# Seven products in place of eight block products in the down projection, on one Trainium2 core

## The chip, the core and the metric

The kernel runs on one core of a Trainium2 chip. The metric is the device time of one execution in microseconds (us). Names of the engines in the profile: PE is TensorE (matmuls), PEld its weight loads, DVE is VectorE, ACT is ScalarE, POOL is GpSimd, SP is SyncE, which here issues the transfers of weights.

## The reference, cut to what matters

Two layers of a transformer-like trunk on 512 tokens of width 1024, all in float32. A layer has a mixing part (projection, attention and gated position mixing, output projection), which the change leaves alone but for names and buffers, and an MLP part:

```python
    for l in range(DEPTH):                       # DEPTH = 2
        h = rms_norm(x, norm_mix[l])
        ...
        x = x + jnp.concatenate([att, sgu], axis=-1) @ w_o[l]
        h = rms_norm(x, norm_ffn[l])             # (512, 1024)
        x = x + jnp.square(jax.nn.relu(h @ w_up[l])) @ w_down[l]   # w_up (1024, 4096), w_down (4096, 1024)
    return rms_norm(x, norm_final)
```

## The kernel before, in words

**Three matmuls for one.** Every operand of a large product is kept as a high part (a fast 32-bit format, float32r) and a low part (what the rounding left). `three` issues high times low, high times high and low times high into one PSUM bank. Each is 128x128 stationary by 512 moving columns.

**Weight groups.** All weights arrive as 128x1024 tiles ("groups", 512 KB), in the order in which TensorE uses them. SP loads group n into `raw` (four slots) once the low part of group n-4 has been made. ACT's `high(n)` copies it to `whi`, which waits for group n-4 to have been used (`w_used`), and GpSimd then makes `wlo` = raw - whi (L277). All low parts but the very first are made by GpSimd; `LOW_BY_DVE` names the one that VectorE makes. `whi` and `wlo` have four slots each.

**A quarter.** The MLP's hidden width of 4096 goes in four quarters of 1024, so there are eight quarters in both layers. A quarter begins with the up phase: eight groups, 24 matmuls each, group m giving 128 hidden channels for all 512 tokens in its own PSUM bank. Behind each group VectorE takes the bank with a max against 0 into `z` (`rectified`), ACT squares it into `pp` and copies it to the high part `ahi`, and VectorE subtracts for the low part `alo` (`hidden_low`, L995). VectorE's order puts the low part of group m-1 behind the max of group m. The down phase follows: eight groups of 24 matmuls, four for each half of the output columns, with four banks (one for each 128 tokens) per half. VectorE adds each finished bank to `xt` (`add`, L971). In quarter 3 the second half goes tile by tile, so that norm and transposes (`turn`) of the next stage follow each tile.

**What orders the work.** Each engine runs its own list in program order, held together by counting semaphores. A late instruction holds up everything behind it on its engine. TensorE's list is strict as well: up groups 0 to 7, then the down groups.

## Time and profile before

| | us |
|---|---|
| median of 3 runs | 1012.36 (1010.86 to 1012.49) |
| the profiled execution, whole | 1011.46 |
| its span, first to last instruction | 1009.6 |
| TensorE busy in the span | 997.3 |
| VectorE, ScalarE, GpSimd busy | 320.6, 377.2, 422.1 |

The whole time and the span of the profiled execution differ by 1.9 us, which lies outside the instructions. Busy time of an engine is the union of its instructions, so TensorE's 997.3 us says that it had something in flight nearly all the time. The rows below come from that execution; times in the timeline are from the start of the span.

### The profile page before, as it was taken

The page shows a single profiled execution, that of the slowest core. Times are in us where ns is not written, and L with a number is a line of the kernel's source. Part 1 is how long each engine was busy: PE and PEld are TensorE (multiplying, and loading weights), DVE is VectorE, ACT ScalarE, POOL GpSimd, SP SyncE. Part 2 cuts the span into 40 slices and gives each one's busy share as a digit, 9 for nine tenths or more (in the row PEclk, how much of TensorE's full clock was granted, in tenths as well). Part 3 has the DMA queues.
Part 4 walks back from the last instruction along what each step waited for, and adds up shares of the span by engine and source line. Part 5 has one row for each costly group of instructions (what it writes and reads, how often), then busy time and mean ns, then how long its engine had stood idle before and what let it go on. Part 6 is the DMA issues. An engine that isn't in the chain of part 4 may idle for free.

```text
span 1009.6 us, 11616 instructions
## 1 busy us (share of the span) xinstructions
PE 997.3 (99%) x4820; PEld 826.8 (82%) x4820; DVE 320.6 (32%) x468; ACT 377.2 (37%) x620; POOL 422.1 (42%) x177
## 2 busy tenths in 40 slices
PE   8999999999999999999999999999999999999997
PEld 5788789888888888888887888898888888888886
DVE  5575434221221222122338752422112212212223
ACT  5556425421431332233255663443124224323322
POOL 2554225444444444344246334254444444443440
PEclk9999999999999999999999999999999999999999
DMA  8332112332222222322134212132323222223212
GB/s 291 106 112 84 63 63 89 120 125 84 105 101 87 105 94 93 105 90 99 63 110 146 84 64 83 44 125 104 124 85 104 98 90 105 90 98 105 86 40 83
DMA packets 28819, 99.64 MB, mean 99 GB/s; under 512 B 4320, under 2 KB 4448, under 8 KB 28768
## 3 DMA queue, kind: packets, MB, share of 16 engines
q1 hardware_dynamic: 28176, 97.79, 28.0%
q10 hardware_dynamic: 592, 1.12, 0.3%
q8 instruction: 38, 0.62, 0.2%
q14 instruction: 13, 0.11, 0.0%
HBM read 96.80 MB, written 2.10 MB: 98 GB/s over the span
## 4 chain that ended last, share of the span: by engine, by line
PE 97%; ACT 1%; POOL 1%; DVE 0%; issue 0%; DVEq 0%; ACTq 0%
PE bank L286 15%; PE bank L289 15%; PE bank L287 15%; PE bank L288 15%; PE bank L290 15%; PE bank L291 15%; PE bank L315 1%; PE bank L457 1%; PE bank L389 1%; POOL wlo L277 1%; PE bank L424 1%; PE bank L434 1%; PE bank L415 1%; ACT whi L547 0%; ACT L613 0%; ACT pp L613 0%
## 5 line engine op out<-in xcount | busy, mean ns | idle before, releaser
L277 POOL TENSOR_TENSOR wlo<-raw,whi 128x1024 fp32r<-128x1024 f32 x171 | 421.8, 2470 | 562.5 <-ACT whi L547 562.5
L547 ACT ACTIVATE whi<-raw 128x1024 fp32r<-128x1024 f32 x172 | 181.3, 1058 | 495.2 <-PE bank L288 266.4
L289 PE MATMUL bank<-xhi,wlo 128*128 128x512 f32 (+1 forms) x720 | 271.9, 378 | 2.5 <-POOL wlo L277 2.5
L291 PE MATMUL bank<-xlo,whi 128*128 128x512 f32 (+1 forms) x720 | 270.2, 375 | 0.0
L290 PE MATMUL bank<-xhi,whi 128*128 128x512 f32 (+1 forms) x720 | 270.1, 375 | 0.0
L286 PE MATMUL bank<-wlo,ahi 128*128 128x512 f32 x640 | 249.8, 390 | 0.0
L288 PE MATMUL bank<-whi,alo 128*128 128x512 f32 x640 | 249.1, 389 | 0.0
L287 PE MATMUL bank<-whi,ahi 128*128 128x512 f32 x640 | 249.1, 389 | 0.0
L289 PEld LDWEIGHTS bank<-xhi,wlo 128*128 128x128 f32 x720 | 135.6, 188 | 28.0 <-issue 3.7
L291 PEld LDWEIGHTS bank<-xlo,whi 128*128 128x128 f32 x720 | 135.6, 188 | 24.5
L290 PEld LDWEIGHTS bank<-xhi,whi 128*128 128x128 f32 x720 | 135.6, 188 | 23.7
L971 DVE TENSOR_TENSOR xt<-bank,xt 128x512 f32<-128x512 f32 x80 | 55.3, 692 | 313.3 <-PE bank L288 313.3
L286 PEld LDWEIGHTS bank<-wlo,ahi 128*128 128x128 f32 x640 | 120.2, 188 | 25.6 <-issue 0.8
L288 PEld LDWEIGHTS bank<-whi,alo 128*128 128x128 f32 x640 | 120.2, 188 | 24.9
L287 PEld LDWEIGHTS bank<-whi,ahi 128*128 128x128 f32 x640 | 120.2, 188 | 24.6
L990 DVE TENSOR_SCALAR z<-bank 128x512 f32<-128x512 f32 x64 | 44.3, 692 | 264.0 <-PE bank L291 264.0
L995 DVE TENSOR_TENSOR alo<-pp,ahi 128x512 fp32r<-128x512 f32 x64 | 52.8, 825 | 8.3 <-ACT ahi L737 8.3
L737 ACT CAST ahi<-pp 128x512 fp32r<-128x512 f32 x64 | 39.8, 622 | 2.0
L733 ACT ACTIVATE pp<-z 128x512 f32<-128x512 f32 x64 | 39.3, 615 | 0.0
L558 ACT ACTIVATE gv<-xt 128x1024 f32<-128x1024 f32 x20 | 21.3, 1067 | 34.8 <-DVE xt L971 31.9
L568 ACT CAST xhi<-bank 128x512 fp32r<-128x512 f32 x32 | 17.1, 590 | 42.6 <-PE bank L315 42.6
L626 ACT ACTIVATE band<-band,negmax 128x128 f32<-128x128 f32 x64 | 24.8, 388 | 11.6 <-DVE negmax L863 11.6
(80 smaller groups left out, 478.9 us busy)
## 6 DMA issues: line engine op xcount, KB each, us to landing
raw<-weights_in SPq DMA_DIRECT2D x172, 512.0 KB, 3.2
xt<-x_in SPq DMA_DIRECT2D x4, 512.0 KB, 8.2
gbc<-gains_in SPq DMA_DIRECT2D x4, 512.0 KB, 4.2
out_t<-band SPq DMA_DIRECT2D x3, 512.0 KB, 2.6
gbc<-gains_in ACTq DMA_DIRECT2D x1, 512.0 KB, 6.7
bias<-alibi_in ACTq DMA_DIRECT2D x1, 512.0 KB, 8.7
wst<-ws_in SPq DMA_DIRECT2D x2, 256.0 KB, 6.1
bsb<-bs_in SPq DMA_DIRECT2D x4, 128.0 KB, 5.9
```

The source lines that it names most:

```text
L277: pool.tensor_tensor(wlo[:, n % SLOTS, :], raw[:, n % SLOTS, :], whi[:, n % SLOTS, :], ALU.subtract) \
L286: pe.matmul(o, hi[:, tokens], wlo[:, s, wc], start=first, stop=False)
L287: pe.matmul(o, hi[:, tokens], whi[:, s, wc], start=False, stop=False)
L288: return pe.matmul(o, lo[:, tokens], whi[:, s, wc], start=False, stop=last)
L289: pe.matmul(o, wlo[:, s, wc], hi[:, tokens], start=first, stop=False)
L290: pe.matmul(o, whi[:, s, wc], hi[:, tokens], start=False, stop=False)
L291: return pe.matmul(o, whi[:, s, wc], lo[:, tokens], start=False, stop=last)
L547: act.activation(whi[:, n % SLOTS, :], raw[:, n % SLOTS, :], ACT.Copy).then_inc(whi_ready, 1)
L737: act.copy(ahi[:, m, :], pp[:, m % 2, :]).then_inc(hid_hi, 1)
L971: dve.tensor_tensor(xt[:, t, cols], bank(l, b + t)[:, :], xt[:, t, cols], ALU.add).then_inc(x_added, 1)
L990: dve.tensor_scalar(z[:, m % 2, :], bank(l, 4 + m if m < 4 else m - 4)[:, :], 0.0, None, ALU.max) \
L995: dve.tensor_tensor(alo[:, m, :], pp[:, m % 2, :], ahi[:, m, :], ALU.subtract).then_inc(hid_lo, 1)
```

## The change

In each quarter the down projection is taken as one 2x2 block product: hidden H (tokens in two halves of 256 by hidden channels in two halves of 512) times W (hidden channels in two halves by output columns in two halves of 512). Eight block products become seven, of sums and differences of blocks (Strassen's scheme). The hidden blocks are A11, A12, A21, A22, and the sums of them are `hid`'s F1, F2, F5, F6, F7. The weight blocks are B11, B12, B21, B22.

- A product takes two weight groups, and a group now serves 12 matmuls. Fourteen groups in a down phase replace eight: two each for M3, M4, M2, M1, M6, M5, M7 in that order. The transfers stay eight groups a phase (`load_block`). M2 and M5 use B11 and B22 as they land. For the other five VectorE sums two raw groups first (`sum_w3` and so on, ten instructions of 128x1024), and ACT's `high` waits for the sum.
- VectorE makes the low parts of the groups of M1 and M6, four of the fourteen (`low`). GpSimd makes the other ten and those of the eight up groups.
- The up groups come in pairs (j, j+4), one pair for each 128 rows of the four hidden blocks. For each pair ACT squares both groups, then copies A11 and A22 to their high parts (128x512). VectorE subtracts for their low parts, makes the five sums (128x256 each), ACT copies these (128x1280), and VectorE subtracts again (128x1280). All of it is one block in VectorE's list (`factors`).
- A product's result is added to or subtracted from one or two blocks of `xt`: 24 instructions of 128x512 in a phase, where there were eight (`add_product`).
- The raw slots grow from four to ten, and arrays of the mixing part share their memory with those of the MLP. In quarter 3, M5 and M7 go by halves of their tokens (`last_products`), with a norm and a transpose after each half product, and the token tiles come in the order 2, 3, 0, 1. The matmuls that warm TensorE read `pp`, filled by a memset of 128x1024 in place of 128x512.

```diff
+
+A12, A11, A22, F1, F2, F5, F6, F7, A21 = range(9)
+FACTORS = 7
+
+
+M3, M4, M2, M1, M6, M5, M7 = range(7)
+PRODUCTS = ((A11, 0, ((0, 1, 1), (1, 1, 1))), (A22, 1, ((0, 0, 1), (1, 0, 1))), (F2, 2, ((1, 0, 1), (1, 1, -1))),
+            (F1, 0, ((0, 0, 1), (1, 1, 1))), (F6, 1, ((1, 1, 1),)), (F5, 2, ((0, 1, 1), (0, 0, -1))),
+            (F7, 0, ((0, 0, 1),)))
+
+
+RAW_SLOTS = 10
+B11, B12, B21, B22 = range(4)
+BLOCK_SLOT = (0, 4, 2, 8)
+PRODUCT_SLOT = (6, 2, 0, 0, 4, 8, 6)
+PRODUCT_BLOCK = (None, None, B11, None, None, B22, None)
+
+SUMS = (M3, M4, M6, M1, M7)
-LOW_BY_DVE = (0,)
+LOW_BY_DVE = (0,) + tuple(nth(l, down_pos(q, r, g))
+                          for l in range(DEPTH) for q in range(QUARTERS) for r in (M1, M6) for g in range(2))
...
+            def load_up(l, q, i):
+                if q == 0 and i < 4:
+                    wait_low(sp, nth(l, MLP_POS - 4 + i))
+                elif q == 0:
+                    sp.wait_ge(w_used, nth(l, wo_pos(1, 3)) + 1)
+                elif i < 4:
+                    sp.wait_ge(weights_summed, summed_weights(l, q - 1, M7, i % 2))
+                    if i < 2:
+                        wait_low(sp, nth(l, down_pos(q - 1, M1, i)))
+                else:
+                    wait_low(sp, nth(l, down_pos(q - 1, M6 if i < 6 else M7, i % 2)))
+                load(l * LAYER_ROWS + MLP_POS + q * QUARTER_ROWS + i, i)
+
+            def load_block(l, q, b, g):
+                if b != B22:
+                    wait_low(sp, nth(l, up_pos(q, BLOCK_SLOT[b] + g)))
+                elif q == 0:
+                    sp.wait_ge(w_used, nth(l, wo_pos(1, 3)) + 1)
+                else:
+                    wait_low(sp, nth(l, down_pos(q - 1, M5, g)))
+                load(l * LAYER_ROWS + MLP_POS + q * QUARTER_ROWS + KC + 2 * b + g, BLOCK_SLOT[b] + g)
...
+            def product_step(l, q, r, j, k):
+
+                f = PRODUCTS[r][0]
+                return three(bank(l, down_bank(q, r, k))[:, :], fhi[:, f - A11, j, :], flo[:, f - A11, j, :],
+                             nth(l, down_pos(q, r, j // 2)), slice((j % 2) * 512, (j % 2 + 1) * 512), tok(k),
+                             j == 0, j == PAIRS - 1, True)
+
...
+            def product(l, q, r):
+
+                for j in range(PAIRS):
+                    if j % 2 == 0:
+                        wait_low(pe, nth(l, down_pos(q, r, j // 2)))
+                    if r in (M3, M2):
+                        pe.wait_ge(hid_lo, ((l * QUARTERS + q) * PAIRS + j) * 2 + (2 if r == M2 else 1))
+                    for k in range(2):
+                        if j == 0:
+                            product_banks(l, q, r, k)
+                        mm = product_step(l, q, r, j, k)
+                        if k == 0 and j == PAIRS - 1:
+                            mm.then_inc(tile_done, 1)
+                    if j % 2:
+                        mm.then_inc(w_used, 1)
+
+            def last_products(l, q, after):
+
+                for k in range(2):
+                    for r in (M5, M7):
+                        product_banks(l, q, r, k)
+                        for j in range(PAIRS):
+                            if k == 0 and j % 2 == 0:
+                                wait_low(pe, nth(l, down_pos(q, r, j // 2)))
+                            mm = product_step(l, q, r, j, k)
+                            if k == 0 and j == PAIRS - 1:
+                                mm.then_inc(tile_done, 1)
+                            if k == 1 and j % 2:
+                                mm.then_inc(w_used, 1)
+                        after(2 * k + r - M5)
 
             def project(l, pos, before_chunk=None):
                 fm = pos - K_POS
@@ -376,6 +570,7 @@
...
                 for q in range(QUARTERS):
-                    for m in range(3 if q == 0 else 0, KC):
-                        up(l, q, m).then_inc(w_used, 1)
-                    pos = lambda h, g: down_pos(q, h, g)
-                    pe.wait_ge(relu_ready, l * (QUARTERS * KC) + q * KC + 4)
-                    halves(l, 1 + q, 0, PLAIN_PAIRS, pos, ahi, alo, ready_hidden(l, q))
-                    pe.wait_ge(relu_ready, l * (QUARTERS * KC) + q * KC + KC)
+                    for i in range(3 if q == 0 else 0, KC):
+                        up(l, q, i).then_inc(w_used, 1)
+                    for r in (M3, M4, M2, M1, M6):
...
-                def hidden_square(q, m):
-                    i = l * (QUARTERS * KC) + q * KC + m
-                    act.wait_ge(relu_ready, i + 1)
-                    if m >= 2:
-                        act.wait_ge(hid_lo, i - 1)
-                    act.activation(pp[:, m % 2, :], z[:, m % 2, :], ACT.Square).then_inc(hid_ready, 1)
-
-                def hidden_high(q, m):
-                    act.wait_ge(hid_ready, l * (QUARTERS * KC) + q * KC + m + 1)
-                    act.copy(ahi[:, m, :], pp[:, m % 2, :]).then_inc(hid_hi, 1)
+                def hidden_square(q, i):
+
+                    c = (l * QUARTERS + q) * KC + i
+                    act.wait_ge(relu_ready, c + 1)
+                    if i % 2 == 0 and c:
+                        act.wait_ge(hid_lo, c)
+                    to = hid[:, A12:A22 + 1:A22 - A12, :] if i % 2 else hid[:, A11:A21 + 1:A21 - A11, :]
+                    act.activation(to, z[:, i % 2, :].rearrange("p (b t) -> p b t", b=2), ACT.Square) \
+                        .then_inc(hid_ready, 1)
+
+                def hidden_high(q, j):
+                    act.wait_ge(hid_ready, (l * QUARTERS + q) * KC + 2 * j + 2)
+                    act.copy(fhi[:, 0:F1 - A11, j, :], hid[:, A11:F1, :]).then_inc(hid_hi, 1)
+
+                def factors_high(q, j):
+                    act.wait_ge(factors_ready, (l * QUARTERS + q) * PAIRS + j + 1)
+                    act.copy(fhi[:, F1 - A11:, j, :], hid[:, F1:A21, :]).then_inc(hid_hi, 1)
 
                 for q in range(QUARTERS):
-                    for m in range(KC):
-                        hi(up_pos(q, m) + 4)
-                        hidden_square(q, m)
-                        hidden_high(q, m)
-                    for g in range(4):
-                        hi(down_pos(q, 0, g) + 4)
-                    if q < QUARTERS - 1:
-                        for g in range(4):
-                            hi(down_pos(q, 1, g) + 4)
...
+                def rectified(q, i):
+                    c = (l * QUARTERS + q) * KC + i
+                    dve.wait_ge(w_used, nth(l, up_pos(q, i)) + 1)
+                    if i >= 2:
+                        dve.wait_ge(hid_ready, c - 1)
+                    dve.tensor_scalar(z[:, i % 2, :], bank(l, up_bank(q, i))[:, :], 0.0, None, ALU.max) \
+                        .then_inc(relu_ready, 1)
+
+                def factors(q, j):
+
+                    c = (l * QUARTERS + q) * PAIRS + j
+                    dve.wait_ge(hid_hi, 2 * c + 1)
+                    dve.tensor_tensor(flo[:, 0:F1 - A11, j, :], hid[:, A11:F1, :], fhi[:, 0:F1 - A11, j, :],
+                                      ALU.subtract).then_inc(hid_lo, 1)
+                    dve.tensor_tensor(hid[:, F2, :], hid[:, A21, :], hid[:, A22, :], ALU.add)
+                    dve.tensor_tensor(hid[:, F1, :], hid[:, A11, :], hid[:, A22, :], ALU.add)
+                    dve.tensor_tensor(hid[:, F6, :], hid[:, A21, :], hid[:, A11, :], ALU.subtract)
+                    dve.tensor_tensor(hid[:, F5, :], hid[:, A11, :], hid[:, A12, :], ALU.add)
+                    dve.tensor_tensor(hid[:, F7, :], hid[:, A12, :], hid[:, A22, :], ALU.subtract)                         .then_inc(factors_ready, 1)
+                    dve.wait_ge(hid_hi, 2 * c + 2)
+                    dve.tensor_tensor(flo[:, F1 - A11:, j, :], hid[:, F1:A21, :], fhi[:, F1 - A11:, j, :],
+                                      ALU.subtract).then_inc(hid_lo, 1)
...
+                def sum_weights(r, g, a, b, op):
+                    dve.tensor_tensor(raw_at(PRODUCT_SLOT[r] + g), raw_at(a + g), raw_at(b + g), op)                         .then_inc(weights_summed, 1)
+
+                def sum_w3(q, g):
+                    block_landed(q, B22, g)
+                    block_landed(q, B12, g)
+                    wait_low(dve, nth(l, up_pos(q, PRODUCT_SLOT[M3] + g)))
+                    sum_weights(M3, g, BLOCK_SLOT[B12], BLOCK_SLOT[B22], ALU.subtract)
+
+                def sum_w4(q, g):
+                    block_landed(q, B11, g)
+                    block_landed(q, B21, g)
+                    sum_weights(M4, g, BLOCK_SLOT[B21], BLOCK_SLOT[B11], ALU.subtract)
+
+                def sum_w6(g):
+                    sum_weights(M6, g, BLOCK_SLOT[B11], BLOCK_SLOT[B12], ALU.add)
+
+                def sum_w1(q, g):
+                    wait_low(dve, nth(l, down_pos(q, M2, g)))
+                    sum_weights(M1, g, BLOCK_SLOT[B11], BLOCK_SLOT[B22], ALU.add)
+
+                def sum_w7(q, g):
+
+                    wait_low(dve, nth(l, down_pos(q, M3, g)))
+                    dve.wait_ge(weights_summed, summed_weights(l, q, M1, g))
+                    sum_weights(M7, g, PRODUCT_SLOT[M4], PRODUCT_SLOT[M1], ALU.add)
+
+                def add_product(q, r, k):
+
+                    if k == 0:
+                        dve.wait_ge(tile_done, tiled_down(l, q, r))
+                    else:
+                        dve.wait_ge(w_used, nth(l, down_pos(q, r, 1)) + 1)
+                    for row, col, sign in PRODUCTS[r][2]:
+                        before = [(p, i) for p in range(r) for i, at in enumerate(PRODUCTS[p][2]) if at[:2] == (row, col)]
+                        if before:
+                            p, i = before[-1]
+                            dve.wait_ge(x_added, added_down(l, q, p, k) - adds_of(p) + i + 1)
+                        block = xt[:, 2 * row + k, col * 512:(col + 1) * 512]
+                        dve.tensor_tensor(block, block, bank(l, down_bank(q, r, k))[:, :],
+                                          ALU.add if sign > 0 else ALU.subtract).then_inc(x_added, 1)
...
+                for q in range(QUARTERS):
+                    for j in range(2):
+                        rectified(q, 2 * j)
+                        rectified(q, 2 * j + 1)
+                        factors(q, j)
+                    sum_w3(q, 0)
+                    sum_w3(q, 1)
+                    sum_w4(q, 0)
+                    sum_w4(q, 1)
+                    rectified(q, 4)
+                    rectified(q, 5)
+                    factors(q, 2)
+                    sum_w6(0)
+                    rectified(q, 6)
+                    sum_w6(1)
+                    rectified(q, 7)
+                    factors(q, 3)
+                    add_product(q, M3, 0)
+                    add_product(q, M3, 1)
+                    sum_w1(q, 0)
+                    sum_w1(q, 1)
+                    add_product(q, M4, 0)
+                    add_product(q, M4, 1)
+                    low(nth(l, down_pos(q, M1, 0)))
+                    low(nth(l, down_pos(q, M1, 1)))
+                    add_product(q, M2, 0)
+                    add_product(q, M2, 1)
+                    low(nth(l, down_pos(q, M6, 0)))
+                    low(nth(l, down_pos(q, M6, 1)))
+                    sum_w7(q, 0)
+                    sum_w7(q, 1)
+                    add_product(q, M1, 0)
+                    add_product(q, M1, 1)
+                    if q < QUARTERS - 1:
+                        for r in (M6, M5, M7):
+                            add_product(q, r, 0)
+                            add_product(q, r, 1)
+
...
+                norm = 2 * l + 2
+                for i in range(NT):
+                    if i < 2:
+                        add_product(QUARTERS - 1, M6, i)
+                    else:
+                        add_product(QUARTERS - 1, M5, i - 2)
+                        add_product(QUARTERS - 1, M7, i - 2)
+                    if l < DEPTH - 1:
+                        if i:
+                            turned_low(norm, i - 1)
...
```

## Rows read from the trace of the kernel before

**Rows 1.** The page: busy time of each engine, share of the span, instructions.
```profile
PE 997.3 (99%) x4820; PEld 826.8 (82%) x4820; DVE 320.6 (32%) x468; ACT 377.2 (37%) x620; POOL 422.1 (42%) x177
```

**Rows 2.** The page: the chain that ended last, by engine.
```profile
PE 97%; ACT 1%; POOL 1%; DVE 0%; issue 0%; DVEq 0%; ACTq 0%
```

**Rows 3.** TensorE's waits: line, what it waited for, us, times, longest.
```profile
PE bank L289 <- POOL wlo L277: 2.5, 2, 1.3
```

**Rows 4.** Windows of one quarter, up and down: each engine's busy us (instructions), clock, DMA.
```profile
335.01:378.53 43.52, 43.52 (x193) 36.04 (x192) 9.13 (x15) 16.48 (x22) 19.19 (x8) 1.00 0.28 97
378.53:422.05 43.52, 43.52 (x193) 36.04 (x192) 7.96 (x11) 9.62 (x10) 19.20 (x8) 1.00 0.29 96
```

**Rows 5.** Timeline of TensorE, two matmuls in sequence: start, us, line.
```profile
341.16 0.39 PE L290 MATMUL bank<-xhi,whi 128*128 128x512 f32 x1
341.38 0.39 PE L291 MATMUL bank<-xlo,whi 128*128 128x512 f32 x1
```

**Rows 6.** Instructions by line and shape: count, busy us, mean ns, idle before.
```profile
L971 DVE TENSOR_TENSOR xt<-bank,xt 128x512 f32<-128x512 f32 x80 | 55.3, 692 | 313.3 <-PE bank L288 313.3
L995 DVE TENSOR_TENSOR alo<-pp,ahi 128x512 fp32r<-128x512 f32 x64 | 52.8, 825 | 8.3 <-ACT ahi L737 8.3
...
L779 DVE TENSOR_TENSOR wlo<-raw,whi 128x1024 fp32r<-128x1024 f32 x1 | 1.2, 1225 | 0.5 <-ACT whi L547 0.5
L547 ACT ACTIVATE whi<-raw 128x1024 fp32r<-128x1024 f32 x172 | 181.3, 1058 | 495.2 <-PE bank L288 266.4 <-PE bank L291 227.7 <-DMA raw<-weights_in 1.1
L737 ACT CAST ahi<-pp 128x512 fp32r<-128x512 f32 x64 | 39.8, 622 | 2.0
...
L277 POOL TENSOR_TENSOR wlo<-raw,whi 128x1024 fp32r<-128x1024 f32 x171 | 421.8, 2470 | 562.5 <-ACT whi L547 562.5
```

**Rows 7.** Timeline of VectorE: two instructions back to back, twice.
```profile
345.89 0.69 DVE L990 TENSOR_SCALAR z<-bank 128x512 f32<-128x512 f32 x1 [4.75 <-PE bank L291]
346.50 0.68 DVE L995 TENSOR_TENSOR alo<-pp,ahi 128x512 fp32r<-128x512 f32 x1
...
558.88 0.29 DVE L851 SCALAR_TENSOR_TENSOR band<-bank,bias 128x128 f32<-128x128 f32 x1 [0.41 <-PE bank L389]
559.08 0.55 DVE L854 SCALAR_TENSOR_TENSOR band<-bank,bias 128x384 f32<-128x384 f32 x1
```

**Rows 8.** Timelines of ACT, GpSimd and VectorE behind the last up group of a quarter.
```profile
378.59 1.06 ACT L547 ACTIVATE whi<-raw 128x1024 fp32r<-128x1024 f32 x1 [3.21 <-PE bank L291]
379.55 0.62 ACT L733 ACTIVATE pp<-z 128x512 f32<-128x512 f32 x1
...
379.73 2.40 POOL L277 TENSOR_TENSOR wlo<-raw,whi 128x1024 fp32r<-128x1024 f32 x1 [3.04 <-ACT whi L547]
...
380.85 1.82 DVE L995 TENSOR_TENSOR alo<-pp,ahi 128x512 fp32r<-128x512 f32 x1 [1.04 <-ACT ahi L737]
```

**Rows 9.** Timelines of VectorE and GpSimd in the mixing part.
```profile
53.72 2.50 DVE L840 TENSOR_TENSOR gv<-gv,grstd 128x512 f32<-128x512 f32 x1
...
53.27 2.40 POOL L277 TENSOR_TENSOR wlo<-raw,whi 128x1024 fp32r<-128x1024 f32 x1 [3.88 <-ACT whi L547]
```

**Rows 10.** The same timelines where VectorE began first.
```profile
155.03 1.28 DVE L766 SCALAR_TENSOR_TENSOR band<-xt,rr,gbc 128x1024 f32<-128x1024 f32 x1
...
155.77 2.79 POOL L277 TENSOR_TENSOR wlo<-raw,whi 128x1024 fp32r<-128x1024 f32 x1 [17.55 <-ACT whi L547]
```

**Rows 11.** The same timelines, with a PSUM operand on VectorE's side.
```profile
309.17 0.69 DVE L971 TENSOR_TENSOR xt<-bank,xt 128x512 f32<-128x512 f32 x1 [13.53 <-PE bank L288]
...
309.01 2.41 POOL L277 TENSOR_TENSOR wlo<-raw,whi 128x1024 fp32r<-128x1024 f32 x1 [3.04 <-ACT whi L547]
```

**Rows 12.** DMA issues: KB each, median us to landing.
```profile
raw<-weights_in SPq DMA_DIRECT2D x172, 512.0 KB, 3.2
```

**Rows 13.** Windows at the end of the kernel, columns as in rows 4.
```profile
1004.00:1005.00 1.00, 0.00 (x0) 0.00 (x0) 0.00 (x0) 1.00 (x2) 0.00 (x0) 1.00 0.00 0
1005.00:1006.00 1.00, 0.00 (x0) 0.00 (x0) 0.41 (x2) 0.42 (x3) 0.00 (x0) 0.76 0.00 0
```

More of the change, by code:

```diff
@@ new lines, in block_loads, with summed_weights, order, adds_of @@
+def block_loads(l, q, b, g):
+    slot = BLOCK_SLOT[b] + g
+    return loads(l, slot) + MIX_LOADS[slot] + (q + 1) * QUARTER_LOADS[slot]
+def summed_weights(l, q, r, g):
+    return ((l * QUARTERS + q) * len(SUMS) + SUMS.index(r)) * 2 + g + 1
+def order(norm):
+    return (2, 3, 0, 1) if norm and norm % 2 == 0 else (0, 1, 2, 3)
+def adds_of(r):
+    return len(PRODUCTS[r][2])
+ADDS_DOWN = 2 * sum(adds_of(r) for r in range(len(PRODUCTS)))
+ADDS = 2 * NT + QUARTERS * ADDS_DOWN
+TILED = 2 * (NT - 1) + QUARTERS * len(PRODUCTS)
@@ new lines, in added, with added_down, tiled, tiled_down @@
+def added(l, h, t):
+    return l * ADDS + h * NT + t + 1
+def added_down(l, q, r, k):
+    i = 2 * sum(adds_of(p) for p in range(r)) + (k + 1) * adds_of(r)
+    if q == QUARTERS - 1 and r == M5:
+        i += k * adds_of(M7)
+    elif q == QUARTERS - 1 and r == M7:
+        i -= (1 - k) * adds_of(M5)
+    return l * ADDS + 2 * NT + q * ADDS_DOWN + i
+def tiled(l, h, t):
+    return l * TILED + h * (NT - 1) + t + 1
+def tiled_down(l, q, r):
+    return l * TILED + 2 * (NT - 1) + q * len(PRODUCTS) + r + 1
@@ L246, in _ @@
             load_x(1)
-            load(0)
+            load_mix(0, 0)
             load_x(2)
-            load(1)
+            load_mix(0, 1)
             load_x(3)
             for l in range(DEPTH):
-                for pos in range(2 if l == 0 else 0, PER_LAYER):
-                    load(nth(l, pos))
+                for pos in range(2 if l == 0 else 0, MLP_POS):
+                    load_mix(l, pos)
                     if pos == K_POS:
@@ new lines, in _ @@
+                for q in range(QUARTERS):
+                    for j in range(2):
[34 more added lines that the diff above has]
+                            add_product(q, r, 1)
```

412 lines of the change are left out of this document (226 added, 186 removed).

## The prediction

> **What bounds the kernel now.** I read the busy shares first [rows 1], then the chain that ended last [rows 2]: TensorE is busy 997.3 of 1009.6 us and makes 97% of the chain. Its waits for other engines [rows 3] are a few us in all. The windows of one quarter [rows 4] show the steady state: 43.52 us for the up phase and as much for the down phase, each filled by 192 matmuls, so one takes 43.52/192 = 0.2267 us, which the starts of two in sequence confirm [rows 5]. A quarter is 87.04 us and the granted clock is full. So the time falls by whatever matmuls fall away, as long as nothing else comes to hold TensorE. The same windows show what is free: VectorE 17.1 us busy, ACT 26.1, GpSimd 38.4 of 87.04.
>
> **One resource that no busy share shows.** A subtraction with two SBUF inputs on VectorE takes 0.68 us alone [rows 7], but 0.83 in the mean [rows 6]. Behind the last up group [rows 8] it starts at 380.85 under a GpSimd subtraction that ends at 379.73 + 2.40 = 382.13, and ends at 382.67, 0.54 behind that. In the mixing part [rows 9] one starts at 53.72 and ends at 56.22, again 0.55 behind the GpSimd instruction's end at 55.67. The other way round [rows 10], GpSimd starts at 155.77 under a VectorE instruction that ends at 156.31, and takes 2.79 in place of 2.40. With a PSUM operand VectorE isn't held [rows 11]: 0.69 us in the middle of a GpSimd instruction. So the two engines take turns, whole instructions long, whenever VectorE has two SBUF inputs. I call that the port. The Trainium skill says the same (SBUF — State Buffer, section "SBUF: two separate sides"): the pair is an exclusive lock, held for the whole instruction by whoever starts first. That rule speaks against this change, which puts nearly all of its added VectorE work on that side; the trace agrees, by 0.54 us behind the holder's end.
>
> **What falls away.** A down phase has 14 groups of 12 matmuls, 168 for 192. 24 x 0.2267 = 5.44 us a quarter, 43.5 us in eight. A quarter without stalls would be 81.6 us.
>
> **What comes on.** Back to back, VectorE's starts are 0.61 us apart for 512 elements, 0.20 for 128 [rows 7]; at 0.08 less than its length of 1.225 us [rows 6] a 1024-element one takes 1.15. From these points, 256 elements take 0.34 and 1280 take 1.41 (estimates along that line). Per quarter:
> - port: `factors` 4 x (0.61 + 5 x 0.34 + 1.41) = 14.9; weight sums 10 x 1.15 = 11.5; low parts 4 x 1.15 = 4.6; in all 31.0 on VectorE, where 8 x 0.61 = 4.9 were. GpSimd 18 x 2.40 = 43.2 (16 x 2.40 before). Together 74.2 of 81.6 us: 91%, from 50%.
> - off the port: eight maxima (4.9, as before) and 24 additions, 24 x 0.61 = 14.6 for 8 x 0.69.
> - ACT: 22 copies `whi` at 1.06 [rows 6], eight squares at 0.62, four copies of 512 at 0.62 and four of 1280 at 1.28 (along 0.622 for 512 and 1.058 for 1024): 36 us, not a bound in itself.
>
> Nothing of this touches TensorE unless it is late, so I lay a quarter out in order, zero at its first up matmul. Up group i is done at 5.44(i+1). Handing on costs 0.03 to 0.08 each time; `whi`, the square and the copy behind a group end 1.0, 1.6 and 2.3 us after its completion [rows 8].
>
> **The up phase.** Pair 0 is due at 10.88 and VectorE ends `factors` at 19.6, before group 3 is due at 21.76: no debt yet. Pair 1: copy at 24.05, but GpSimd makes a low part from 22.95 to 25.35, so the first subtraction ends at 25.9, the five sums at 27.65, ACT's copy at 29.0, the second subtraction at 30.5. Then come four weight sums, 4 x 1.15, and the low part of M3's first group takes the port between them (2.4): 37.5. The maxima of groups 4 and 5, due at 27.2 and 32.6, are taken at 37.5 to 38.7. ACT is held too: its list has M3's second `whi` between the two squares, so the pair's copy ends at 40.9. GpSimd has the port until 42.2; first subtraction 42.75, sums 44.5, copy 45.85, second subtraction 47.35. M4's first low part (waiting since 46.9) has the port to 49.75, a weight sum to 50.9, then group 6's max, another sum and group 7's max end at 53.25. Square, copy, subtraction: 55.3.
>
> **The down phase.** M3 is due at 43.52 and works through its four 128-row steps at 1.36 us each. The fourth needs pair 3's low part: due 47.6, there at 55.3. **Stall 1: 7.7 us.** M3 ends at 56.7, M4 at 62.1. M2 needs `factors` of pair 3 done and its own weights. In VectorE's five sums M4's second low part takes the port (to 58.3), so ACT's copy ends at 60.9, M2's `whi` behind it at 61.9, the second subtraction at 62.4, and GpSimd's low part runs from there to 64.85. **Stall 2: 2.75.** Meanwhile VectorE adds M3 (four, 2.45); M2's second low part keeps the port to 67.2, M1's two weight sums end at 69.5, and in its list four additions of M4 come before the low part of M1, which it makes itself: 73.05. M2 ended at 70.3. **Stall 3: 2.75.** M1 runs to 78.5. The low parts of M6 alternate with those of M5: 77.7 on VectorE, 80.1 GpSimd, 81.2 VectorE, just when M6's second group is due (78.5 + 2.72). M6 to 83.95, M5 to 89.4; M7's weight sums wait behind the port to 85.85, its low parts are there at 88.3 and 90.65, due 89.4 and 92.1. M7 ends at 94.8. The next quarter's first group (load after 84.7, 3.2 us to land [rows 12]) has its low part at 93.0. Loads are otherwise early: B12 may go from group 5's low part at 14.5, and is summed from 30.5 on.
>
> A quarter so takes 81.6 + 7.7 + 2.75 + 2.75 = 94.8 us, +7.8 on 87.04; eight of them +62.4.
>
> **The ends of the phases.** In quarter 0 the first three up groups complete 2.72 us apart, so pair 0's work reaches into pair 1: about 1.8 more, twice. In quarter 3, M7's first half follows M5's first half after 2.72 us instead of 5.44 and finds its low parts late (due 86.7, there 88.3; 89.7 against 90.65): 2.6, twice. In layer 0 norms and transposes come every 2.72 us, while VectorE's and ACT's part of one (addition 0.69, square and root 1.5, norm 1.4) and what lies between needs about 4.2: 2.5 more, once. The memset costs up to 0.5 at the start; I take 0.4. Together 3.6 + 5.2 + 2.5 + 0.4 = 11.7.
>
> Sum against the profiled execution: 1011.5 + 62.4 + 11.7 = 1085.6. The median of the runs shown lies 0.9 above it, so I forecast **1086 us**. Its own range is 1055 to 1108: the turn in which the port is taken can move stall 1 by one GpSimd instruction (2.4) and stalls 2 and 3 by half of that, some 3 to 4 a quarter at the low end and 2 to 3 at the high end.
>
> **The rivals.**
>
> *The port's waits don't reach TensorE: faster.* Without them my layout gives pair 1 at 29.3, the four sums at 33.8, pair 3's first low part at 48.1 (stall 1: 0.5), M2 no stall, and M1's low part 1.5 late. A quarter is 81.6 + 2.0 = 83.6, -3.4; eight give -27.5, with little at the ends: 985. For it: GpSimd is free for 3 us after each low part in the up phase [rows 8], and seven of eight of today's subtractions slip in there. Against it: `factors` lasts over 8 us from the group's end, longer than the 5.44 between two GpSimd instructions, so it must meet one or two each time. It decides below 5.44 us of stalls a quarter, when of 13.2 less than 41% reaches TensorE. Chance 0.13, for this and what lies between it and no gain.
>
> *The clock falls in stall 1: slower still.* After the last matmul the granted clock falls from 1.00 to a mean of 0.76 in the third microsecond [rows 13], to its lower level of 1.2 GHz in the end; stall 1 is longer than that, and stall 2 about as long. What it then costs no row shows. The lower bound is nothing, since M3's last step and M4, 30 matmuls, have the 2.75 of stall 2 behind them to be late in. The upper is all 30 at double time, 6.8 more, less the 2.75: +4.0 a quarter, +32 in all, 1118. As M4 may be late for free, I take nothing. Chance 0.15 for over 1108.
>
> **Chances.** Forecast 0.68 (1055 to 1108), clock 0.15, the port hidden or nearly 0.13, a middle of 1010 to 1055 0.04, of which little lies within 0.2%, about what a measurement of this kernel can tell from no change. That is faster 0.14, same 0.02, slower 0.84. A range of 1048 to 1114 leaves out the faster case and the clock's far end.
>
> **What would show it.** In the profile after: TensorE has 192 matmuls fewer on these lines and waits some 105 us in all, most of it for `flo` (VectorE) in the fourth step of M3, once a quarter, then for `wlo` by GpSimd at M2 and by VectorE at M1. The second subtraction of `factors` and the weight sums show means well above 1.5 and 1.2 us wherever GpSimd works. A quarter lasts 93 to 97 us. I am wrong if those means are near their bare lengths, or if `flo` of the last pair comes within 2 us of M3's fourth step; wrong by the clock if the granted clock shows half speed in M4 and M2 starts later than its weights are ready.

## The result

The changed kernel takes 1095.7 us (1095.1 to 1095.8), 1.083 times the kernel before (95% interval 1.081 to 1.085): 8.3% slower, where 1086 us was forecast. The profiled execution's span is 1093.6 us.

The page, busy times and the chain that ended last, and TensorE's waits:

```profile
PE 996.5 (91%) x4628; PEld 808.2 (74%) x4628; DVE 710.0 (65%) x870; ACT 445.3 (41%) x668; POOL 491.3 (45%) x193
...
PE 55%; DVE 28%; ACT 10%; issue 4%; POOL 2%; DVEq 0%; ACTq 0%
```
```profile
PE bank L440 <- DVE flo L1202: 58.4, 8, 8.3
PE bank L440 <- DVE wlo L983: 17.7, 8, 2.3
PE bank L440 <- POOL wlo L431: 3.2, 5, 1.1
```

Against [rows 1 to 3]: 192 matmuls fewer, and yet TensorE is busy as long; VectorE has gone from 32% to 65% and holds 28% of the chain. The eight waits for `flo` (L1202, the first subtraction of `factors`) are stall 1, once a quarter; the eight for VectorE's `wlo` are stall 3. Stall 2, M2's wait for GpSimd's `wlo`, is hardly there: 0.3 and 0.4 us in two quarters, under 0.15 in the other six.

The windows of one quarter, up and down phase, columns as in [rows 4]:

```profile
356.40:399.92 43.52, 43.52 (x193) 36.04 (x192) 24.23 (x30) 14.96 (x18) 18.95 (x8) 1.00 0.19 65
399.92:450.80 50.88, 41.33 (x170) 32.40 (x168) 43.37 (x46) 19.68 (x20) 26.37 (x11) 0.93 0.20 69
```

The up phase is what it was. The down phase takes 50.9 us for 168 matmuls that would fill 38.1. VectorE is busy 43.4 of them, and the granted clock is down to 0.93.

Inside this quarter (it begins at 356.40), VectorE's and GpSimd's timelines:

```profile
385.31 1.49 DVE L1210 TENSOR_TENSOR flo<-hid,fhi 128x1280 fp32r<-128x1280 f32 x1 [1.33 <-ACT fhi L937]
...
396.97 1.82 DVE L1202 TENSOR_TENSOR flo<-hid,fhi 128x512 fp32r<-128x512 f32 x1 [2.23 <-ACT fhi L933]
...
403.21 3.38 DVE L1217 TENSOR_TENSOR rawx<-raw,rawx 128x1024 f32<-128x1024 f32 x1
...
410.27 0.69 DVE L1202 TENSOR_TENSOR flo<-hid,fhi 128x512 fp32r<-128x512 f32 x1 [1.34 <-ACT fhi L933]
...
411.55 2.60 DVE L1206 TENSOR_TENSOR hid<-hid 128x256 f32<-128x256 f32 x1
```
```profile
402.81 2.71 POOL L431 TENSOR_TENSOR wlo<-raw,whi 128x1024 fp32r<-128x1024 f32 x1 [4.56 <-ACT whi L738]
411.27 2.59 POOL L431 TENSOR_TENSOR wlo<-raw,whi 128x1024 fp32r<-128x1024 f32 x1 [5.76 <-ACT whi L738]
```

The weight sum at 403.21 needs 1.2 us alone and takes 3.38, because it waits for the GpSimd instruction that ends at 405.52. A 256-element sum, 0.41 us alone, takes 2.60 at 411.55. M3's fourth step wants `flo` at 404.0 and has it at 410.96, 54.6 us into the quarter (forecast: 55.3).

The granted clock (the last column but two) through stall 1, windows of 2 us of the same quarter:

```profile
404.00:406.00 2.00, 0.08 (x1) 0.00 (x0) 2.00 (x1) 0.00 (x0) 1.51 (x1) 1.00 0.00 0
406.00:408.00 2.00, 0.00 (x0) 0.00 (x0) 2.00 (x3) 0.63 (x1) 0.00 (x0) 0.80 0.00 0
408.00:410.00 2.00, 0.00 (x0) 0.00 (x0) 0.93 (x2) 1.01 (x2) 0.00 (x0) 0.50 0.00 0
410.00:412.00 2.00, 0.98 (x2) 0.83 (x3) 1.73 (x4) 1.20 (x2) 0.73 (x1) 0.50 0.00 0
412.00:414.00 2.00, 2.00 (x6) 1.57 (x5) 2.00 (x1) 0.00 (x0) 1.86 (x1) 0.50 0.00 0
414.00:416.00 2.00, 2.00 (x10) 1.61 (x10) 0.82 (x3) 1.15 (x1) 0.00 (x0) 0.99 0.00 0
```

TensorE stops at 404. The mean of 0.80 between 406 and 408 puts the fall to the lower level (1.2 GHz) at about 407.2. Matmuls start again at 411, and the clock is full again from 414. Stall 3 of the quarter before shows a second fall, which the prediction didn't have:

```profile
330.00:332.00 2.00, 0.12 (x1) 0.00 (x0) 2.00 (x3) 1.76 (x2) 0.00 (x0) 1.00 0.00 0
332.00:334.00 2.00, 1.64 (x4) 1.36 (x5) 2.00 (x4) 0.00 (x0) 0.00 (x0) 0.53 0.01 4
334.00:336.00 2.00, 2.00 (x8) 1.52 (x7) 2.00 (x5) 0.00 (x0) 0.00 (x0) 0.62 0.00 0
```

### The profile page after: what moved, and what is told of

The parts are those of the page before. It is cut to its first block, busy times and chain, and to the rows that moved or that the text cites. A ratio compares the mean times of both kernels' runs of the same rounds, so it can differ in the third digit from the quotient of the medians.

```text
span 1093.6 us, 11885 instructions
## 1 busy us (share of the span) xinstructions
PE 996.5 (91%) x4628; PEld 808.2 (74%) x4628; DVE 710.0 (65%) x870; ACT 445.3 (41%) x668; POOL 491.3 (45%) x193
## 4 chain that ended last, share of the span: by engine, by line
PE 55%; DVE 28%; ACT 10%; issue 4%; POOL 2%; DVEq 0%; ACTq 0%
PE bank L440 9%; PE bank L441 8%; PE bank L442 8%; PE bank L443 8%; PE bank L445 8%; PE bank L444 8%; DVE raw L1217 7%; DVE rawx L1217 5%; DVE xt L1255 4%; DVE flo L1202 4%; ACT fhi L937 3%; DVE hid L1206 2%; ACT whi L738 2%; POOL wlo L431 2%; ACT fhi L933 1%
## 5 line engine op out<-in xcount | busy, mean ns | idle before, releaser
L431 POOL TENSOR_TENSOR wlo<-raw,whi 128x1024 fp32r<-128x1024 f32 x107 | 275.3, 2582 | 312.7 <-ACT whi L738 312.6
L431 POOL TENSOR_TENSOR wlo<-rawx,whi 128x1024 fp32r<-128x1024 f32 x80 | 215.9, 2710 | 271.6 <-ACT whi L738 271.5
L440 PE MATMUL bank<-wlo,fhi 128*128 128x512 f32 x448 | 190.7, 426 | 77.2 <-DVE flo L1202 58.4
L441 PE MATMUL bank<-whi,fhi 128*128 128x512 f32 x448 | 186.2, 416 | 0.0
L442 PE MATMUL bank<-whi,flo 128*128 128x512 f32 x448 | 185.7, 414 | 0.0
L738 ACT ACTIVATE whi<-rawx 128x1024 fp32r<-128x1024 f32 x96 | 100.6, 1056 | 173.3 <-PE bank L442 73.6
L440 PEld LDWEIGHTS bank<-wlo,fhi 128*128 128x128 f32 x448 | 90.6, 202 | 108.1 <-DVE flo L1202 61.9
L1255 DVE TENSOR_TENSOR xt<-xt,bank 128x512 f32<-128x512 f32 x192 | 119.9, 677 | 41.5 <-PE bank L442 41.0
L442 PEld LDWEIGHTS bank<-whi,flo 128*128 128x128 f32 x448 | 90.3, 202 | 22.1
L441 PEld LDWEIGHTS bank<-whi,fhi 128*128 128x128 f32 x448 | 91.1, 203 | 20.6
L1202 DVE TENSOR_TENSOR flo<-hid,fhi 128x512 fp32r<-128x512 f32 x32 | 49.4, 1543 | 55.9 <-ACT fhi L933 55.9
```

The source lines that it names most:

```text
L431: pool.tensor_tensor(wlo[:, n % SLOTS, :], raw_at(source(n)[0]), whi[:, n % SLOTS, :], ALU.subtract) \
L440: pe.matmul(o, hi[:, tokens], wlo[:, s, wc], start=first, stop=False)
L441: pe.matmul(o, hi[:, tokens], whi[:, s, wc], start=False, stop=False)
L442: return pe.matmul(o, lo[:, tokens], whi[:, s, wc], start=False, stop=last)
L738: act.activation(whi[:, n % SLOTS, :], raw_at(slot), ACT.Copy).then_inc(whi_ready, 1)
L1202: dve.tensor_tensor(flo[:, 0:F1 - A11, j, :], hid[:, A11:F1, :], fhi[:, 0:F1 - A11, j, :], ALU.subtract).then_inc(hid_lo, 1)
```

## The experiments

Diffs are against the changed kernel unless said otherwise.

### 1. The port taken out

```diff
...
-   pool.tensor_tensor(wlo[:, n % SLOTS, :], raw_at(source(n)[0]), whi[:, n % SLOTS, :], ALU.subtract)
+   pool.tensor_tensor(wlo[:, n % SLOTS, 0:64], raw_at(source(n)[0])[:, 0:64], whi[:, n % SLOTS, 0:64], ALU.subtract)
```

The other columns of three of the four `wlo` slots are set to zero once, at the start.

> The changed kernel with one thing cut: GpSimd makes the low part of only the first 64 of each group's 1024 columns (the other columns of the low part are left out), so that it holds the port for some 0.3 us a group in place of 2.4. VectorE's and ACT's lists, their order, and TensorE's work are untouched. Theory (the turns at the port delay VectorE, and that stalls TensorE): the wait of M3 for the last pair's low part falls from 7 us to under 1.5 a quarter, a quarter falls from 94 to 96 us to 84 to 86, and the whole time is 995 to 1012 us. Rival (VectorE's list is simply too long and in the wrong order, and the port adds little): M3's wait stays above 5 us and the time above 1060 us.

Measured, in two runs: 990.0 us, 0.978 of the kernel before (interval 0.976 to 0.980), 5 us below the range expected. TensorE's waits, and a weight sum's line:

```profile
PE bank L443 <- DVE flo L1205: 5.2, 8, 0.8
```
```profile
L1220 DVE TENSOR_TENSOR rawx<-raw,rawx 128x1024 f32<-128x1024 f32 x16 | 20.5, 1280 | 0.0
```

In the changed kernel this sum's mean was

```profile
L1217 DVE TENSOR_TENSOR rawx<-raw,rawx 128x1024 f32<-128x1024 f32 x16 | 36.7, 2292 | 0.0
```

Stall 1 is 0.65 us a quarter where it was 7.3, with VectorE's list in the same order; quarters take 83.7 to 83.8. A shorter low part on GpSimd also has TensorE's weights ready sooner, which helps at M2 and M1, but not at `flo`: in the quarter shown, no idle time of VectorE or ACT between 361 and 411 ends with GpSimd, only with each other or TensorE. So it is the waiting at the port that makes VectorE's list late. With GpSimd nearly off the port the seven products gain, to within 5 us of the first rival's 985.

### 2. The four low parts given back to GpSimd

```diff
-LOW_BY_DVE = (0,) + tuple(nth(l, down_pos(q, r, g))
-                          for l in range(DEPTH) for q in range(QUARTERS) for r in (M1, M6) for g in range(2))
+LOW_BY_DVE = (0,)
...
-                    low(nth(l, down_pos(q, M1, 0)))
-                    low(nth(l, down_pos(q, M1, 1)))
...
-                    low(nth(l, down_pos(q, M6, 0)))
-                    low(nth(l, down_pos(q, M6, 1)))
```

> The named part undone: GpSimd makes the low parts of all fourteen groups of a down phase, VectorE none. Theory (turns at the port): VectorE's list gets 4.6 us shorter a quarter, but the port carries 4 x 2.4 in place of 4 x 1.15, 5.0 us more, so the time moves by less than 1% either way: 1088 to 1104 us. M1's wait, now for GpSimd's low part, stays between 1.5 and 3.5 us. Rival (the four low parts on VectorE are what stalls TensorE): M1's wait goes and the time falls by 8 x 2.3 = 18 us or more, to under 1078.

Measured: 1082.9 us (1.070, interval 1.069 to 1.072), 12.9 less than the changed kernel, between the two expectations. TensorE's waits in the third quarter (from 357 to 451):

```profile
PE bank L439 <- DVE flo L1201: 7.0, 1, 7.0
PE bank L439 <- POOL wlo L430: 0.9, 2, 0.6
```

Stall 1 stays at 7.0. M1's wait of 2.3, which I expected to stay at 1.5 to 3.5, is 0.6 here and 0.6 to 1.2 in the eight quarters; only at the end of a layer's last quarter does one for a low part reach 1.6. GpSimd begins on M1's first group as soon as its high part is made, while VectorE had a second sum and four additions ahead of it. And the clock now falls once a quarter, not twice. So letting VectorE make four low parts costs 13 us here; the larger loss lies in the rest of the scheme.

### 3. Weight sums in VectorE's gaps

```diff
-SUMS = (M3, M4, M6, M1, M7)
+SUMS = (M4, M3, M6, M1, M7)
...
-                        factors(q, j)
+                        factors(q, j, None, lambda: sum_w4(q, j))      # ahead of the wait for ACT's second copy
                     sum_w3(q, 0)
                     sum_w3(q, 1)
-                    sum_w4(q, 0)
-                    sum_w4(q, 1)
                     rectified(q, 4)
                     rectified(q, 5)
-                    factors(q, 2)
-                    sum_w6(0)
+                    factors(q, 2, lambda: sum_w6(0), lambda: sum_w6(1))  # ahead of its first and second wait for ACT
                     rectified(q, 6)
-                    sum_w6(1)
```

> Nothing is added or left out; four of VectorE's weight sums are only moved. M4's two go between the five sums and the second subtraction of pairs 0 and 1, M6's two into the same place and ahead of the first subtraction of pair 2, where VectorE waits 1.3 to 2.2 us for ACT. Theory (stall 1 is VectorE's serial list, lengthened by turns at the port, and work in its gaps is free): M3's wait of 7 us falls to under 1 us; M2's grows to 1 to 2.5, M1's stays at 2 to 3; a quarter takes 87 to 89 us and the time is 1030 to 1048. Rival (the port is the bound by its load, 91% of a quarter): moving work within the quarter leaves that load, so the waits move from M3 to M2 and M1 and the time stays above 1075.

Measured: 1033.1 us (1.021, interval 1.020 to 1.023), as the theory had it, 62.6 less than the changed kernel with the same work. The waits of the quarter whose first max is at 344.8:

```profile
PE bank L440 <- DVE wlo L983: 2.2, 1, 2.2
PE bank L440 <- POOL wlo L431: 1.1, 1, 1.1
```

Stall 1 is gone, and with it the fall of the clock behind it. The port carries the same work as before, 91% of a quarter without stalls by the prediction's count, so that load isn't what made stall 1; it is what stands in VectorE's list in front of pair 3.

### 4 and 5. Where the operands lie

Both move the arrays in memory and change no instruction. The first lays the mixing part's and the MLP's arrays right behind `xlo`, the small arrays behind them. The second only adds a pad:

```diff
+        sb("pad", [P, 96])
         with ExitStack() as mixer:
```

> The same instructions in the same order; only the arrays of the mixing part and the MLP (the hidden factors' high and low parts among them) are laid out right behind the high and low parts of x, at the addresses that the output projection's operands had in the kernel before, and the small arrays behind them. In the changed kernel every matmul whose stationary operand lies in these arrays starts 0.2335 us after the last, where 0.2267 was, in the output projection too, whose instructions did not change. Theory (the place of the operands in memory costs 0.0068 us a matmul): the spacing goes back to 0.2267, 8 x 168 and 2 x 192 matmuls save 9.1 + 2.6 us less what stalls take up, and the time falls by 6 to 12 us to 1084 to 1090. Rival (the slower spacing comes from something else, the shape of the factors or load on memory by the other engines): spacing and time stay, 1094 to 1097.

> The changed kernel with 384 unused bytes a partition laid in front of the arrays of the mixing part and the MLP, nothing else. Their start moves from byte 131328 to 131712; 131328 is 256 above a multiple of 512, 131712 is 128 above one, as are all operands of the kernel before. Theory A (what counts is where an operand lies within 512 bytes): the matmuls with these stationary operands go back from 0.2335 to 0.2267 us apart, as with the arrays moved, and the time is 1089 to 1093 us. Theory B (what counts is how far up in memory they lie, over 128 KB): the spacing stays 0.2335 and the time 1094 to 1097 us.

Measured: 1091.9 us (1.079, interval 1.077 to 1.080), less of a gain than the 6 to 12 us expected, and 1091.5 us (1.079, interval 1.077 to 1.081). Matmuls of the output projection, whose code the change leaves alone, first in the changed kernel, then with the arrays moved, then with the pad:

```profile
131.28 0.40 PE L442 MATMUL bank<-whi,alo 128*128 128x512 f32 x1
131.52 0.39 PE L440 MATMUL bank<-wlo,ahi 128*128 128x512 f32 x1
131.75 0.40 PE L441 MATMUL bank<-whi,ahi 128*128 128x512 f32 x1
131.99 0.39 PE L442 MATMUL bank<-whi,alo 128*128 128x512 f32 x1
```
```profile
131.25 0.39 PE L440 MATMUL bank<-wlo,ahi 128*128 128x512 f32 x1
...
131.93 0.39 PE L440 MATMUL bank<-wlo,ahi 128*128 128x512 f32 x1
```
```profile
131.27 0.39 PE L441 MATMUL bank<-wlo,ahi 128*128 128x512 f32 x1
...
131.95 0.39 PE L441 MATMUL bank<-wlo,ahi 128*128 128x512 f32 x1
```

Three spacings are 0.71 us in the first and 0.68 in the others (two matmuls are left out of each). In the trace the slow starts are 0.229 and 0.238 us apart in turn, 0.2335 in the mean, the others 0.2267. So 0.0068 us a matmul hangs on where the operand starts: theory A, since the padded array lies higher up in memory than the slow one. Only 4 of the 11.7 us come back. While stalls set the pace, TensorE reaches them earlier and waits longer: with the arrays moved `flo` 59.3 us for 58.4, VectorE's `wlo` 18.6 for 17.7, GpSimd's 3.9 for 3.2. That is 2.5 of the 7.7 us that are missing; what becomes of the rest was not shown.

### 6. M1's low part ahead of M4's additions

```diff
                     sum_w1(q, 0)
                     sum_w1(q, 1)
+                    low(nth(l, down_pos(q, M1, 0)))
                     add_product(q, M4, 0)
+                    low(nth(l, down_pos(q, M1, 1)))
                     add_product(q, M4, 1)
-                    low(nth(l, down_pos(q, M1, 0)))
-                    low(nth(l, down_pos(q, M1, 1)))
```

> VectorE makes the low part of M1's first group ahead of M4's four additions, and that of the second between them, where both came behind all four. Nothing is added. Theory (stall 3, M1's wait of 2.2 us for VectorE's low part, is the place of that instruction in VectorE's list): the wait goes to under 0.4 us a quarter, the second fall of the clock that follows it in most quarters goes too (1.4 us), and the time falls by 16 to 29 us to 1066 to 1080. Rival (VectorE is as late with everything behind, so the wait moves on to M6 or M7): under 6 us are gained, 1089 or above.

Measured: 1095.4 us (1.083, interval 1.081 to 1.085): nothing gained, and the theory as I put it fell. M1's wait did go, but M6's two low parts, VectorE's and then GpSimd's timeline, show where it went:

```profile
430.80 5.79 DVE L983 TENSOR_TENSOR wlo<-rawx,whi 128x1024 fp32r<-128x1024 f32 x2
```
```profile
429.78 2.39 POOL L431 TENSOR_TENSOR wlo<-rawx,whi 128x1024 fp32r<-128x1024 f32 x1 [8.26 <-ACT whi L738]
432.58 2.93 POOL L431 TENSOR_TENSOR wlo<-rawx,whi 128x1024 fp32r<-128x1024 f32 x1 [0.41 <-ACT whi L738]
```

Two low parts that take 2.35 us together when nothing holds them, and 4.56 in the changed kernel, now take 5.79: with TensorE earlier, they meet GpSimd's for M5. M6 waits 2.0 us in M1's place.

### 7. Experiments 3, 4 and 6 together

> The three edits together: the four weight sums in VectorE's gaps, M1's low part ahead of M4's additions, and the arrays at the addresses with the shorter spacing. From the runs alone: sums in the gaps 1033 us; less 8 x 2.2 for M1's wait, less 1.5 in the four quarters that showed a fall of the clock behind it, less 4 to 12 for the spacing: 995 to 1006 us, 0.5 to 1.7% faster than the kernel before. Rival (the port's load of 91% comes up as the next bound once the list's order is right, and the time stays above 1012 us).

Measured: 1025.7 us (1.014, interval 1.012 to 1.015). My sum failed: what experiment 6 moved to M6 stays (2.0 to 2.4 us a quarter for VectorE's `wlo`), with 1.4 at M2. The time is the rival's, over 1012, but not its reason: experiment 12 loads the port more, since GpSimd makes M6's low parts too, and takes 1001.

### 8. Stall 1 filled with matmuls

```diff
+                    if r == M3 and j == PAIRS - 1:
+                        pe.wait_ge(relu_ready, (l * QUARTERS + q) * KC + 4)
+                        for i in range(28):
+                            pe.matmul(bank(l, down_bank(q, M4, i % 2))[:, :], ...)   # thrown away
                     if r in (M3, M2):
                         pe.wait_ge(hid_lo, ...)
```

> The changed kernel with 28 more matmuls a quarter (6.4 us) in front of M3's fourth step, into the banks that M4 begins anew, whose sums are thrown away: TensorE works through stall 1 in place of waiting. Theory (the clock falls in stall 1, but what it costs falls into M2's wait for its weights, as the prediction argued): M3's wait is under 1 us, the fall of the clock behind it goes, M2's wait for GpSimd's low part grows from under 0.5 to 1 to 2 us, and the time stays within 6 us of the changed kernel's 1095.7. Rival (the slow clock in M3 and M4 costs its full 1.6 us a quarter or more): the time falls by 12 us or more, to under 1084.

Measured: 1095.4 us (1.083, interval 1.082 to 1.085), no change. The waits in the third quarter (from 357 to 452):

```profile
PE bank L440 <- DVE wlo L988: 2.3, 1, 2.3
PE bank L440 <- POOL wlo L431: 1.7, 1, 1.7
PE bank L440 <- DVE flo L1207: 0.7, 1, 0.7
```

In the changed kernel M2's wait is 0.4 and M3's 6.9. The mean granted clock goes from 0.959 to 0.986 and buys nothing: M4 at full clock only has TensorE wait for M2's weights.

### 9 to 12. Towards a version that gains

All four have the sums in the gaps and the arrays moved. The first leaves all low parts of the down phase to GpSimd; the second also lets ACT make M2's high part sooner; the third lets VectorE make M1's, GpSimd M6's; the fourth puts both of M1's ahead of M4's additions.

```diff
# on top of experiment 3 and the moved arrays: the edit of experiment 2
-                    low(nth(l, down_pos(q, M1, 0)))
...
```

> The sums in VectorE's gaps and the arrays at the better addresses, and GpSimd makes all low parts of the down phases. Theory (in the down phase an instruction of VectorE with two SBUF inputs waits behind GpSimd and holds up its list, so its four low parts cost more than GpSimd's own): TensorE no longer waits for low parts by VectorE (2.4 us a quarter in the run with all three edits); what stays is M2's wait of 1.4 us for GpSimd, and up to 1 us more at M1. A quarter takes 84.5 to 85.5 us, the time is 1004 to 1014 us, about that of the kernel before. Rival (GpSimd, with 14 low parts of 2.4 us in some 38 us of down phase and turns at the port between, is late from M1 on): waits for GpSimd of over 3 us a quarter, and 1020 us or more.

Measured: 1017.4 us (1.006, interval 1.005 to 1.007). TensorE no longer waits for VectorE's low parts, for GpSimd's it waits 3.0 us a quarter: between the two. GpSimd makes all fourteen in a row and is late three times.

```diff
# on top of experiment 9, in ACT's list
                     hi(up_pos(q, KC - 1) + 4)
+                    hi(down_pos(q, M3, 0) + 4)      # M2's first group
                     factors_high(q, PAIRS - 1)
...
```

> As the kernel with the sums in the gaps and all low parts by GpSimd, and ACT makes the high part of M2's first group ahead of its last copy of factors, while it waits for VectorE's five sums. Theory (M2's 1.4 us are the order of ACT's list): GpSimd has the low part 1 to 2 us sooner, M2's wait falls under 0.5, and the time is 6 to 12 us under that of the kernel without it, 996 to 1006. Rival (the low part then takes the port amid the five sums or ahead of the second subtraction, and M2 waits for that one instead): within 4 us of the kernel without it.

Measured: 1020.3 us (1.008, interval 1.007 to 1.009), the rival. The low parts now take the port amid the five sums, VectorE's and GpSimd's timeline:

```profile
382.46 2.62 DVE L1209 TENSOR_TENSOR hid<-hid 128x256 f32<-128x256 f32 x1
385.01 2.62 DVE L1210 TENSOR_TENSOR hid<-hid 128x256 f32<-128x256 f32 x1
```
```profile
382.19 5.16 POOL L430 TENSOR_TENSOR wlo<-raw,whi 128x1024 fp32r<-128x1024 f32 x2 [1.29 <-ACT whi L737]
```

Two sums of 0.41 us each wait out a GpSimd instruction, and the second subtraction ends 2.2 us later in the quarter. M2's first wait is gone, but its second group waits 0.9 us, and M1 waits 1.8 for 1.3 and starts 62.8 us into the quarter as before. The 2.9 us more are in part the clock: it fell five times in this profile before the last matmul, and not once in that of experiment 9. Middle quarters with such a fall take 86.5 us, the one without it 85.9, and those of experiment 9 85.8.

```diff
# on top of experiment 7
-    for r in (M1, M6) for g in range(2))
+    for r in (M1,) for g in range(2))
...
-                    low(nth(l, down_pos(q, M6, 0)))
-                    low(nth(l, down_pos(q, M6, 1)))
```

> The three edits (sums in the gaps, M1's first low part ahead of M4's additions, the better addresses) with M6's two low parts given back to GpSimd and M1's left on VectorE. Theory (the 2.0 us wait at M6 is one low part of VectorE's waiting out GpSimd's for M5): that wait goes, 1.4 at M2 and 0.4 at M1 stay, and the time is 1004 to 1013 us. Rival (M1's own, which come right behind two weight sums, cost the same in another place): 1018 us or more.

Measured: 1012.1 us (1.0014, interval 1.0005 to 1.0023), the upper end of the theory's range. M6's wait is gone, M1's is 1.4, not the 0.4 expected. VectorE's second low part for M1 was issued 0.2 us behind GpSimd's first for M6:

```profile
395.93 3.27 DVE L983 TENSOR_TENSOR wlo<-raw,whi 128x1024 fp32r<-128x1024 f32 x1
```
```profile
395.71 8.11 POOL L431 TENSOR_TENSOR wlo<-rawx,whi 128x1024 fp32r<-128x1024 f32 x3 [4.33 <-ACT whi L738]
```

```diff
# on top of experiment 11
                     low(nth(l, down_pos(q, M1, 0)))
-                    add_product(q, M4, 0)
                     low(nth(l, down_pos(q, M1, 1)))
+                    add_product(q, M4, 0)
                     add_product(q, M4, 1)
```

> As the kernel in which VectorE makes M1's low parts alone, but both of them ahead of all four additions of M4, where the second stood between them. There the second was issued 0.2 us after GpSimd had begun M6's first, took 3.27 us in place of 1.2 and held M1 for 1.4 us a quarter. Theory (turns at the port: a start 1.2 us earlier comes before GpSimd's): the second low part takes under 1.5 us, M1's wait goes, a quarter falls from 85.3 to about 84, and the time is 999 to 1005 us, about 1% under that of the kernel before. Rival (what is moved ahead only pushes M4's additions into M6's way, or GpSimd's low part is first all the same): 1009 us or more.

Measured: 1000.9 us (0.989, interval 0.988 to 0.991), 1.1% faster than the kernel before. The two low parts come ahead of GpSimd and take their bare length:

```profile
390.73 2.36 DVE L983 TENSOR_TENSOR wlo<-raw,whi 128x1024 fp32r<-128x1024 f32 x2
```
```profile
392.85 7.24 POOL L431 TENSOR_TENSOR wlo<-rawx,whi 128x1024 fp32r<-128x1024 f32 x3 [4.34 <-ACT whi L738]
```

A quarter is 83.65 us, 2.05 over the 81.6 without stalls; TensorE's waits for GpSimd's low parts are 15.5 us in all, 1.4 of these 2.05 us in a middle quarter.

## Why the prediction was right

The measured time lies 9.7 us above the forecast and inside its range. The mechanism held: VectorE's instructions with two SBUF inputs wait for GpSimd's, the last pair comes late, and TensorE stalls. By its steps:

- **What falls away.** 192 matmuls fewer, as counted.
- **The port.** Right, and shown by experiment 1. The first subtraction's mean is 1.54 us (0.69 bare), the weight sums' 2.2 to 2.3, except M3's (`rawx<-rawx`, 16 of the 80), which take their bare 1.2. I had said the second subtraction's would be well above 1.5 too; it is 1.49, its bare length, in all 32 cases:

```profile
L1202 DVE TENSOR_TENSOR flo<-hid,fhi 128x512 fp32r<-128x512 f32 x32 | 49.4, 1543 | 55.9 <-ACT fhi L933 55.9
L1210 DVE TENSOR_TENSOR flo<-hid,fhi 128x1280 fp32r<-128x1280 f32 x32 | 47.8, 1493 | 42.6 <-ACT fhi L937 42.6
```

A mean near the bare length was one of my signs of being wrong, and for this line it came. My own layout had given the second subtraction no turn to wait for either: in ACT's list the high part that lets GpSimd begin stands behind that pair's copy.

- **Stall 1.** 7.7 forecast, 6.9 to 7.0 measured in six quarters, and 8.3 in the first quarter of each layer, where pair 0's work reaches into pair 1 (58.4 over eight).
- **Stalls 2 and 3.** 2.75 each; at most 0.4, and 2.1 to 2.3 measured. Stall 2 is small for two reasons. M3's end and M4 ran at the slow clock and arrived late, which experiment 8 turned round: full clock, and M2 waits 1.7. That is 1.3 of the 2.4 us. Most of the rest is that M2's weights were there at 63.6 us into the quarter, 64.85 forecast.
- **The clock.** I took nothing for it, with the reason that M4 may be late for free. Right for stall 1, as experiment 8 shows. What I left out is a second fall, behind stall 3, where nothing takes it up: the quarter without one took 94.40 us (starts at 361.84 and 456.24), the other middle ones 95.7 to 95.9. At 1.3 to 1.5 us each that makes some 10 us in the seven quarters of eight that have it (an estimate from these quarters).
- **The spacing.** I carried 0.2267 us over to the new matmuls; it was 0.2335. That is 1.1 us a quarter and 2.6 in the output projections. Of these 11.7 us only 4 came back with the better addresses (experiments 4 and 5).
- **The quarters.** 94.8 forecast for those in the middle; 95.7, 94.4, 95.9 and 95.9 measured. That the sum came out so near is in part luck: smaller stalls (79 us of waits in all, 105 forecast) stand against the clock and the spacing, which it had at nothing.
- **The ends.** 1.5 us of the start, where I took 0.4. The last quarter was forecast 10.4 us longer than before and was 13.2 (101.15 from its first max, 87.95 before): at the very end VectorE's list is still behind, and three additions stand where one did.

```profile
1085.84 2.07 DVE L1255 TENSOR_TENSOR xt<-xt,bank 128x512 f32<-128x512 f32 x3
...
1089.44 0.16 DVE L961 RECIPROCAL rr<-rt 128x1 f32<-128x1 f32 x1 [1.54 <-ACT rt L754]
```

The last matmul ended at about 1083.4, so these begin 2.5 us late and end 1.4 later than one would; together that is the 3.9 us by which the tail grew.

The first rival failed by its own condition: 9.6 us a quarter reached TensorE as waits, over the 5.44 that would decide it. What stays open is how experiment 1's gain splits between the free port and the sooner weights at M2 and M1; at stall 1 it is the port alone.

## What to carry to other kernels

Look for VectorE instructions with two SBUF inputs beside a GpSimd that works in SBUF: each may cost a whole GpSimd instruction more than its own length, so price a serial chain of them by how many GpSimd instructions begin within it, not by busy shares. The load on the shared resource (91%, the prediction's count) told little; moving four sums into waits that were there anyway gave back 63 us, and 1.2 us of order decided between 1012 and 1001. A stall taken out of such a chain moves the next instructions into other turns, so look again after each edit.

## What was not expected of the hardware

- A matmul with a 128x128 stationary operand and 512 columns starts 0.2267 us after the last when that operand's array begins 128 bytes above a multiple of 512 (by the layout of these kernels all others do), and 0.2335 when it begins 256 above. Which other offsets are slow wasn't tried.
- The granted clock fell behind stall 1 (7 us without matmuls), but in seven quarters of eight behind stall 3 too, which is only 2.1 to 2.3 us long. The same wait at the same place of the kernel can so differ by 1.3 to 1.5 us in what it costs. In experiment 3, where stall 1 and its fall are gone, middle quarters with a fall behind this wait take 88.1 us and those without it 86.5.
